# Dilated value units placed between the pairs of low-rank units, and the first two of each loaded singly

### What does this kernel compute?

```python
proj = x @ w_in                                    # 1024 -> 672 + 1536 + 2048
q_a, kv_a, k_r, qkv_d, gates = jnp.split(proj, SPLITS, axis=-1)
q  = rms_norm(q_a, g_q_a) @ w_uq                   # latent attention, rotary on part of q and on k_r
kv = rms_norm(kv_a, g_kv_a) @ w_ukv
y_a = mla_attention(...) @ w_o_mla
o_b = dilated_attention(q_d, k_d, v_d)             # qkv_d: queries, keys, values, 512 wide each
g = sigmoid(gates + b_gate)
mixed = (g[:, :, 0] * y_a + g[:, :, 1] * (o_b @ w_o_dil)) @ w_out
h = layer_norm(ALPHA * x + mixed)
out = layer_norm(ALPHA * h + square(relu(h @ w_ff1)) @ w_ff2)
```

### Which lines change?

The order of units becomes lora 0, lora 1, dv 0, lora 2, lora 3, dv 1, and so on, with the lora end step ahead of dv 3 and the norm step right behind it. The loads follow the same order: x 0, lora 0, x 1, lora 1 and each dv unit are transfers of one unit (x 0 and lora 0 share one place of 1 MB, x 1 and lora 1 another), the other x and lora units stay in pairs. The columns of constants move from lora 1 to lora 0.

```diff
+FIRST = [u for i in range(KD // 2) for u in (("lora", 2 * i), ("lora", 2 * i + 1), ("dv", i))]
-UNITS = ([("lora", k) for k in range(KD)] + [("dv", i) for i in range(KD // 2)] + [("dqk", k) for k in range(KD - 2)]
+UNITS = (FIRST + [("dqk", k) for k in range(KD - 2)]
...
-CARRIED = {("lora", 1): (("cols", COLS_W, 48),), ("lora", 3): (("const", CONST_W, 176),)}
+CARRIED = {("lora", 0): (("cols", COLS_W, 48),), ("lora", 3): (("const", CONST_W, 176),)}
...
-    if _n < KD:
-        SPLITS.append(("x", _n))
+    if _u[0] == "lora":
+        SPLITS.append(("x", _u[1]))
...
-GROUPS = [[[(kind, k), (kind, k + 1)]] for k in range(0, KD, 2) for kind in ("x", "lora")]
-for _kind, _lo, _hi in (("dv", 0, KD // 2), ("dqk", 0, KD - 2), ...
+GROUPS = [[[("x", k)], [("lora", k)]] for k in range(2)] + [[[("dv", 0)]]]
+for _n in range(1, KD // 2):
+    GROUPS += [[[(_kind, 2 * _n), (_kind, 2 * _n + 1)]] for _kind in ("x", "lora")] + [[[("dv", _n)]]]
+for _kind, _lo, _hi in (("dqk", 0, KD - 2), ...
...
-ORDER += _units("lora", 0, KD) + [("lora_end", 0)]
-ORDER += _units("dv", 0, 1) + [("lora_norm", 0)] + _units("dv", 1, KD // 2) + [("dv_end", 0)]
+ORDER += [("unit", UN[_u]) for _u in FIRST[:-1]] + [("lora_end", 0), ("unit", UN[FIRST[-1]]), ("lora_norm", 0), ("dv_end", 0)]
...
-                    if BEFORE[n][0] == "x":
+                    if BEFORE[n][0] in ("x", "lora"):
                         sp.wait_ge(xo_set, BEFORE[n][1] + 1)
```

More of the change, by code:

```diff
@@ L100 @@
 PITCH = PAIR
-CARRIED = {("lora", 1): (("cols", COLS_W, 48),), ("lora", 3): (("const", CONST_W, 176),)}
+CARRIED = {("lora", 0): (("cols", COLS_W, 48),), ("lora", 3): (("const", CONST_W, 176),)}
 SPLITS = []
 for _n, _u in enumerate(UNITS):
-    if _n < KD:
-        SPLITS.append(("x", _n))
+    if _u[0] == "lora":
+        SPLITS.append(("x", _u[1]))
     if _u in RN:
         SPLITS.append(_u)
-GROUPS = [[[(kind, k), (kind, k + 1)]] for k in range(0, KD, 2) for kind in ("x", "lora")]
-for _kind, _lo, _hi in (("dv", 0, KD // 2), ("dqk", 0, KD - 2), ("uq", 0, NQL), ("dqk", KD - 2, KD), ("ukv", 0, 2), ("z", 0, 2 * KD),
+GROUPS = [[[("x", k)], [("lora", k)]] for k in range(2)] + [[[("dv", 0)]]]
+for _n in range(1, KD // 2):
+    GROUPS += [[[(_kind, 2 * _n), (_kind, 2 * _n + 1)]] for _kind in ("x", "lora")] + [[[("dv", _n)]]]
+for _kind, _lo, _hi in (("dqk", 0, KD - 2), ("uq", 0, NQL), ("dqk", KD - 2, KD), ("ukv", 0, 2), ("z", 0, 2 * KD),
                         ("o", 0, 2 * PAIRS), ("out", 0, KD), ("ff1", 0, NFB * KD)):
```

### What did one profiled run look like?

One profiled execution on the slowest core, in us unless ns is written; L12 is line 12 of the kernel. 1 busy time (PEld: TensorE's weight loads), 2 busy tenths in 40 slices (PEclk: granted clock), 3 DMA queues, 4 the chain that ended last, 5 costly groups with the idle time before them and its releaser, 6 DMA issues.

```text
span 221.8 us, 2892 instructions; the slowest of 8 cores (209.8 to 221.8 us)
## 1 busy us (share of the span) xinstructions
PE 208.4 (94%) x1167; PEld 129.8 (59%) x1167; DVE 72.3 (33%) x135; ACT 73.2 (33%) x142; POOL 45.3 (20%) x50
## 2 busy tenths in 40 slices
PE   5499999999999899999999998998999999999991
PEld 2199988889999796653535335432333334666650
DVE  0388988925656333504211013032200000000004
ACT  2556697334546445633461123004012112100000
POOL 2135999991082004400000000000000000000000
PEclk9999888888888888888888888886888899999997
DMA  6999999999995979999999999999999999980001
GB/s 156 266 324 342 332 358 322 347 344 347 341 303 198 278 260 289 315 352 297 297 325 338 347 346 344 332 355 341 346 347 344 346 343 352 337 302 32 0 0 47
DMA packets 9966, 64.28 MB, mean 290 GB/s; under 512 B 1113, under 2 KB 1369, under 8 KB 3042
## 3 DMA queue, kind: packets, MB, share of 16 engines
q1 hardware_dynamic: 9808, 63.97, 86.3%
q10 hardware_dynamic: 146, 0.13, 0.2%
HBM read 63.84 MB, written 0.26 MB: 289 GB/s over the span
## 4 chain that ended last, share of the span: by engine, by line
PE 89%; DVE 4%; DMA 4%; ACT 1%; issue 1%; DVEq 0%; SPq 0%; ACTq 0%
PE bank L1022 31%; PE bank L978 29%; PE bank L1072 13%; DMA raw_loads<-in_xw 4%; PE bank L973 3%; DVE weight_parts L747 2%; PE bank L1171 2%; PE bank L1197 2%; PE bank L1181 2%; PE bank L1275 1%; PE bank L1218 1%; ACT weight_parts L549 1%; PE bank L1239 1%; PE bank L1246 1%; PE bank L1167 1%
## 5 line engine op out<-in xcount | busy, mean ns | idle before, releaser
L978 PE MATMUL bank<-weight_parts,x_t 128*128 128x288 f32 (+1 forms) x168 | 34.9, 371 | 0.0
L747 DVE TENSOR_TENSOR weight_parts<-raw_loads,weight_parts 128x1024 fp32r<-128x1024 f32 (+2 forms) x25 | 30.4, 1239 | 13.6 <-ACT weight_parts L549 13.5
L978 PEld LDWEIGHTS bank<-weight_parts,x_t 128*128 128x128 f32 x168 | 31.3, 220 | 3.1
L549 ACT ACTIVATE weight_parts<-raw_loads 128x1024 fp32r<-128x1024 f32 (+2 forms) x25 | 23.0, 937 | 17.5 <-PE bank L978 9.5
L1022 PE MATMUL bank<-raw_loads,h_t 128*64 128x512 f32 x80 | 20.5, 660 | 0.0
L978 PE MATMUL bank<-x_t,weight_parts 128*128 128x384 f32 x96 | 20.3, 368 | 0.0
L882 DVE BATCH_NORM_STATS2 bn_statistics<-bank 128x6 f32<-128x256 f32 x2 | 0.9, 432 | 58.8 <-PE bank L1072 58.8
L978 PEld LDWEIGHTS bank<-x_t,weight_parts 128*128 128x128 f32 x96 | 19.3, 218 | 0.7
L1022 PE MATMUL bank<-raw_loads,x_own 128*64 128x512 f32 x64 | 18.0, 704 | 0.0
L973 PE MATMUL bank<-weight_parts,x_own_parts 128*128 128x384 f32 (+1 forms) x32 | 10.7, 420 | 3.2 <-DVE weight_parts L747 3.2
L666 ACT ACTIVATE deviation<-deviation,eps 128x1 f32<-128x1 f32 x2 | 0.6, 296 | 38.8 <-DVE deviation L890 38.8
(11 more groups left out here) (187 smaller groups left out, 274.3 us busy)
## 6 DMA issues: line engine op xcount, KB each, us to landing
raw_loads<-in_w SPq DMA_DIRECT2D x32, 1024.0 KB, 20.8
late_raw_loads_of_ring<-in_w SPq DMA_DIRECT2D x12, 1024.0 KB, 18.3
late_raw_loads_of_x<-in_w SPq DMA_DIRECT2D x4, 1024.0 KB, 17.1
late_raw_loads_of_values<-in_w SPq DMA_DIRECT2D x4, 1024.0 KB, 18.9
raw_loads<-in_xw SPq DMA_DIRECT2D x4, 512.0 KB, 10.6
late_raw_loads_of_keys<-in_w SPq DMA_DIRECT2D x2, 1024.0 KB, 18.0
raw_loads<-in_xw SPq DMA_DIRECT2D x2, 672.0 KB, 15.4
raw_loads<-in_w SPq DMA_DIRECT2D x1, 768.0 KB, 21.8
```

The lines of the kernel that those rows point to most:

```text
L549: ins = nc.scalar.activation(high, src, copy)
L747: nc.vector.tensor_tensor(dst, src, high.bitcast(F32), ALU.subtract).then_inc(signal, 1)
L978: ins = nc.tensor.matmul(out_, stationary(s), moving(m), start=first and n == 0, stop=last and n == 2)
```

### How fast was the old version?

| | |
|---|---|
| median of 3 runs | 224.37 us |
| profiled execution, its time | 223.98 us |
| its slowest core, span | 221.8 us |
| TensorE busy | 208.4 us (94%) |
| VectorE, ScalarE, GpSimd busy | 72.3, 73.2, 45.3 us |
| chain that ended last | TensorE 89%, VectorE 4%, DMA 4%, ScalarE 1% |
| 10 to 27 us: TensorE busy, granted clock, DMA | 16.28 us, 0.92, 329 GB/s |
| 27 to 48 us | 21.00 us, 0.81, 346 GB/s |
| 48 to 67 us | 19.00 us, 0.81, 323 GB/s |

### What happened to the run time?

The edit saved 5.8% of the run time.

The changed kernel took 211.79 us (median of 6 runs, 210.34 to 221.55) against 224.36 us for the kernel before (6 runs, 223.94 to 224.99). The ratio is 0.9417, 95% interval [0.9349, 0.9485]. The forecast was 222.2 us, range 221.0 to 223.9.

A forecast was written before the change was run, and what follows sets the result against it. The prediction took TensorE to bound the kernel nearly throughout, with only its start exposed. It summed 224.4 - 2.2 (start) - 0.3 (full clock) + 0.3 (rotary wait) = 222.2 us, range 221.0 to 223.9.

The forecast's parts named there:

- The granted clock would be the same before and after: Whole kernel: an unstated assumption; the sum has no clock change beyond perhaps 0.3 us for the moved value unit.
- no term for the clock but 0.3 us: First matmul stage: a value unit now falls in the stretch of full clock, perhaps saving 0.3 us more.
- TensorE bounds the kernel behind its start, so an earlier start shortens it: Behind the first projection unit up to the attention: TensorE, 94% busy, holds the chain; only what stands ahead is exposed.
- The start, 2.2 us earlier: Ahead of the first unit: about 616 KB must land, not 1,208 KB; TensorE starts at 8.5 us, not 10.7.
- No wait behind unit 0: First stage: second unit's data come at about 9.0 us while the first runs; no later wait for loads.
- A wait of 0 to 0.6 us at the rotary transposes: Behind the last low-rank unit: normalisation took 11.4 us, cover is about 11.3, so 0.3 us is added.
- About 2 us of gain at the old clock: Whole kernel: the predicted net gain, from 224.4 to 222.2 us, with 0.80 chance of faster by over 0.3%.
- The strongest way to the other side: Before the key-value transposes: ScalarE and VectorE keep TensorE waiting 3 us or more; kernel 225.3 us; chance of slower 0.07.

### Why was the prediction wrong?

The main cause of the measured 5.8% is the granted clock of TensorE and not a shorter path. In the first measurement six of eight cores of the kernel before, in its profiled execution, fell to 0.81 of the full clock at 18 to 20 us and stayed low to about 180; all cores of the changed kernel kept 1.00 to about 140 us. Two cores of the kernel before, which did not fall early, ended at 209.8 and 210.4 us, as the changed kernel's slowest did at 209.3, while the other six took 221.0 to 221.8. On another chip, where neither kernel's cores fell in most executions, the changed kernel took 210.9 us and the kernel before 209.2 (without the longest runs, nearly all of them with a pair of cores at a low clock; ratio 1.0076, interval 1.0041 to 1.0111). There the change brings nothing.

What the prediction had step by step:

- **The granted clock would be the same before and after.** This is the step that failed. The prediction had no term for the clock but 0.3 us and took 0.81 from 27 us on as given; the changed kernel had 1.00 from 20 to 130 us on core 0, where core 1 of the kernel before had 0.81, and that is worth the 11 us between cores of one and the same program. The profile's table of cores would have warned: cores 4 and 5 of the kernel before ended at 210 us at a mean clock of 0.94 and 0.92. A range of 221.0 to 223.9 left no room for that level.
- **TensorE bounds the kernel behind its start, so an earlier start shortens it.** True only where the clock falls, as in the profile that it was read from. With the clock at 1.00 TensorE overtakes the loads: in the kernel before at full clock DMA was 25% of the chain, TensorE waited 5.0 us for weights in the last matmul stage, and the last loads came in at 196.8 us on the slowest core. The changed kernel on the same chip began 3.0 us earlier in the mean of its cores, was still 2.2 us ahead at 131 us, and had its last loads in no sooner (197.2 against 196.2 us in the mean), so the gain was lost there. With the order of before and only the first two units loaded singly, TensorE began at 6.5 to 8.5 us and the kernel took 206.28 and 206.86 us where the kernel before took 205.92; a pause of 0.4 to 3.2 us put into TensorE of the kernel before cost nothing (ratio 1.0006).
  The Trainium skill (HBM Reference, Specifications (TRN2)) gives an effective 358 GB/s for a core when both cores of a memory domain stream. The kernel before at full clock moved 329 to 341 GB/s in stretches of 20 us from 20 to 180 us with its DMA engines busy throughout, which lies 5 to 8% under that figure and agrees with it as a ceiling; only three slices of 5.2 us in the first profile of the changed kernel lay above it, by up to 4 GB/s.
- **The start, 2.2 us earlier.** The size was low: TensorE's first unit began 3.1 us earlier in the mean of the cores (7.14 against 10.21 us), at 7.02 us on core 0 and not at 8.5, as ScalarE could copy the first weight unit at 4.91 us, where 6.9 had been estimated and the kernel before had 9.01.
- **No wait behind unit 0.** Wrong, and small: four of the eight cores waited 0.25 to 1.00 us for the second weight unit, and on another chip one core waited 3.62 us.
- **A wait of 0 to 0.6 us at the rotary transposes.** Right: 0.29 us.
- **About 2 us of gain at the old clock.** What there is agrees with it, but it is little: where the two cores of the changed kernel fell early, in two runs, they took 217.4 to 219.4 us at a mean clock of 0.85 and the kernel 221.44 and 221.55; those of the kernel before took 221.0 to 221.8 at 0.84 to 0.85 and the kernel 224.36. Two cores fell there and six here, so this is a likeness and not a test.

The strongest way to the other side, waits of 3 us or more at the key-value transposes, did not occur.

The Trainium skill (TensorE: Matmul & The Clock Gate, Part 1) tells of a peak-current limiter that takes a whole die to 13/16 of the clock, and advises to budget all-core dense matmuls at that. The level agrees with the 0.81 of the trace. That the whole die goes does not: in the kernel before cores 6 and 7 had 0.81 while 4 and 5 kept 1.00, and on another chip single pairs fell alone, while most executions there kept a mean of 0.96 or more on all eight cores; the measurement decides here, and the unit to look at is the pair.

What stays open is why the early fall came on six cores of the kernel before and on two cores in two of six runs of the changed one. In that measurement all six runs of the kernel before took the time that goes with it, and two of six of the changed kernel did, so there the change may have kept the clock. Nothing tried afterwards shows how. A pause of TensorE at 16 us did not protect the clock (early falls in 4 of 11 executions), and single loads of the first two units did not either (3 of 10). For the order of units there is no evidence: on the two other chips the orders with value units between had an early fall in 1 of 40 executions and the kernel before in 2 of 47. Chance and the chip remain beside it: the kernel before itself took 224.4, 205.9 and 210.0 us in the three measurements.

### What carries over to other kernels?

Before summing waits, look at the clock and the span of every core: when cores with the same program end 11 us apart, the profile has two regimes, and the page of the slowest core shows only one. Work out what bounds the kernel at each clock; here it was TensorE at 0.81 and the loads at 1.00, and an earlier start shortens only the first. Compare a stage over all cores and not on one of each kernel: two single cores put the gain left at the key-value transposes at 0.3 us, where the mean of eight, on another chip at full clock, put it at 2.5. A change measured on one chip where the clock differs between the two kernels should be timed on a second chip before it is credited.

### What did the runs show of the hardware that was not expected?

- The clock falls by pairs of cores (0 and 1, 2 and 3, 4 and 5, 6 and 7): in nearly every execution with a low core, its pair had it too, such as 0.853 and 0.853 beside 0.984 and 0.994.
- A pair that falls early costs 20 us here: 223 us against 202 us in the same execution of the kernel before with a pause. A fall at about 140 us costs less: mean clocks of 0.92 to 0.94, which went with it in the traces, go with spans of 205 to 213 us.
- Having fallen at 19 us, core 1 of the kernel before stood at 0.81 or below until about 180 us with TensorE busy over 95% of every 20 us, and then had 1.00 with TensorE busy for 20.00 of the next 20 us.
- One kernel took 224.4, 205.9 and 210.0 us in three measurements, 9% apart, with most runs of each within 1% of its median. The chips of the last two were different ones.
